# Norm, scale and turn at the stage seams worked by halves of the columns

## The diff under test

In the last half slot of a token block the six matmuls of columns 0 to 511 go first and signal their end, then those of columns 512 to 1023. The sums, squares, additions and scalings of the norm are made in two passes of 512 columns, each of which waits for, and signals, its own half; the totals of both halves are added where they are used. The eight transposes of a turn go in the order of the columns, four for each half, and each four wait for their half. In `take`, VectorE scales pairs 0 and 1 (before: 0 and 2), ScalarE pairs 2 and 3 (before: 1 and 3), and ScalarE's order is changed with it. The other call sites change their counts alike.

```diff
     def turned_pair(self, stage, tb, p, k):
 
-        bank, at = TURN_BANK[stage] + 2 * tb + p % 2, (p // 2) * S + k * P
+        bank, at = TURN_BANK[stage] + 2 * tb + p // 2, (p % 2) * S + k * P
         return self.ps[:, bank, at:at + P]
...
+SIDES = (slice(0, 512), slice(512, 1024))
+
+
+def side_done(c, tb, side, seam, name):
+
+    if tb == NT - 1 and side == 1:
+        return c.sig("w_used"), c.at[name] + 1
+    return c.sig("side_done"), 3 * (seam - 1) + 2 * tb + side + 1
...
         pe.wait_ge(sig("w_lo"), s + 1)
-        for k in range(2):
-            for xpart, wpart, side in ((0, hi, 0), (0, hi, 1), (0, lo, 0), (0, lo, 1), (1, hi, 0), (1, hi, 1)):
-                w = wpart[:, h, k * D + side * 512:k * D + side * 512 + 512]
-                last = pe.matmul(ps[:, base + 2 * tb + side, :], xs[:, k0 + k, xpart, tok], w,
-                                 start=first and k == 0 and xpart == 0 and wpart is hi,
-                                 stop=final and k == 1 and xpart == 1, skip_group_check=True)
+        parts = [(k, xpart, wpart, side) for k in range(2) for xpart, wpart, side in
+                 ((0, hi, 0), (0, hi, 1), (0, lo, 0), (0, lo, 1), (1, hi, 0), (1, hi, 1))]
+        if final:
+            parts.sort(key=lambda part: part[3])
+        for n, (k, xpart, wpart, side) in enumerate(parts):
+            w = wpart[:, h, k * D + side * 512:k * D + side * 512 + 512]
+            last = pe.matmul(ps[:, base + 2 * tb + side, :], xs[:, k0 + k, xpart, tok], w,
+                             start=first and k == 0 and xpart == 0 and wpart is hi,
+                             stop=final and k == 1 and xpart == 1, skip_group_check=True)
+            if final and n == 5:
+                last.then_inc(sig("side_done"), 1)
         if tb == NT - 1:
             last.then_inc(sig("w_used"), 1)
         elif final:
-            last.then_inc(sig("block0_done"), 1)
+            last.then_inc(sig("side_done"), 1)
...
-    def turn(stage, source, tb):
-        for first in range(2):
-            for p in (first, first + 2):
+    def turn(stage, source, tb, ready, value):
+
+        for side in range(2):
+            pe.wait_ge(sig(ready), value + side)
+            for p in (2 * side, 2 * side + 1):
                 for k in range(2):
                     feature = (2 * p + k) * P
                     tr = pe.transpose(c.turned_pair(stage, tb, p, k), source[:, feature:feature + P], c.ident[:, :])
...
-    pe.wait_ge(sig("normed"), 3)
-    turn(FFN0, c.scr[0], 0)
+    turn(FFN0, c.scr[0], 0, "normed", 5)
     t_half("w_out256", 0, xs_b, 2, 1, False, True)
 
-    first_slots(("gate0.0", "up0.0", "gate0.1"), (4, 6, 0), c.x_of[0], FFN0, "normed", 4, c.scr[1])
+    first_slots(("gate0.0", "up0.0", "gate0.1"), (4, 6, 0), c.x_of[0], FFN0, "normed", 7, c.scr[1])
     feed_forward(0)
     down_half(0, TURNS - 3, 0)
...
         dst, tok = xs[TAKE_TO[stage]], slice(tb * P, tb * P + P)
 
         def scaled(p):
-            act.wait_ge(sig("turned"), 4 * TURN_OF[stage] + 2 * tb + 2)
             for k in range(2):
                 scale, shift = c.modulation(stage, 2 * p + k)
                 src = c.turned_pair(stage, tb, p, k)
@@ -770,16 +778,13 @@
             act.activation(dst[:, 2 * p:2 * p + 2, 0, tok], c.pairs[:, p, :, :], ACT.Copy).then_inc(sig("take_hi"), 1)
 
         half_free(("take", stage, tb))
-        made = scaled(1)
-        act.wait_ge(sig("take_tmp"), 2 * (2 * stage + tb) + 1)
-        high_part(0)
-        step(made)
-        high_part(1)
-        made = scaled(3)
-        act.wait_ge(sig("take_tmp"), 2 * (2 * stage + tb) + 2)
-        high_part(2)
-        step(made)
-        high_part(3)
+        for p in range(2):
+            act.wait_ge(sig("take_tmp"), 2 * (2 * stage + tb) + p + 1)
+            high_part(p)
+        act.wait_ge(sig("turned"), 4 * TURN_OF[stage] + 2 * tb + 2)
+        for p in (2, 3):
+            step(scaled(p))
+            high_part(p)
...
-    def block_done(tb, held, name):
-
-        if tb == 0:
-            act.wait_ge(sig("block0_done"), held)
-        else:
-            act.wait_ge(sig("w_used"), at[name] + 1)
-
-    def rms_squares(tb, held, name):
-        block_done(tb, held, name)
-        mean_square(c.scr[tb], c.tokens_out(0)[tb], c.stats[:, tb:tb + 1])
+    def rms_squares(tb, seam, name):
+        for side, part in enumerate(SIDES):
+            act.wait_ge(*side_done(c, tb, side, seam, name))
+            made = act.activation(c.scr[tb][:, part], c.tokens_out(0)[tb][:, part], ACT.Square, scale=1.0 / 32,
+                                  accum_out=c.stats[:, 8 * side + tb:8 * side + tb + 1])
+        made.then_inc(sig("squares"), 1)
 
     def normed_squares(tb, added):
-        act.wait_ge(sig("x_added"), added)
-        mean_square(c.scr[tb], c.x_res[:, tb, :], c.stats[:, 4 + tb:5 + tb])
+        for side, part in enumerate(SIDES):
+            act.wait_ge(sig("x_added"), added + side)
+            made = act.activation(c.scr[tb][:, part], c.x_res[:, tb, part], ACT.Square, scale=1.0 / 32,
+                                  accum_out=c.stats[:, 4 + 6 * side + tb:5 + 6 * side + tb])
+        made.then_inc(sig("squares"), 1)
 
     def ln_squares(stage, tb):
-        total, minus_mean, sq, r, shift = c.norm_pieces(tb)
+        total, minus_mean, sq, r, shift, more = c.norm_pieces(tb)
         act.wait_ge(sig("ln_mean"), 2 * stage + tb + 1)
...
-        scaled(0)
-        scaled(2)
+        for p in range(2):
+            scaled(p)
         for p in range(4):
             low_part(p)
 
@@ -1210,33 +1214,39 @@
     def add_rms(tb, rstd, gain):
 
         dve.wait_ge(sig("rstd"), rstd)
-        step(dve.scalar_tensor_tensor(c.scr[tb], c.tokens_out(0)[tb], c.stats[:, 2 + tb:3 + tb], gain, ALU.mult, ALU.mult))
-        dve.tensor_tensor(c.x_res[:, tb, :], c.x_res[:, tb, :], c.scr[tb], ALU.add).then_inc(sig("x_added"), 1)
+        for part in SIDES:
+            mark(dve.scalar_tensor_tensor(c.scr[tb][:, part], c.tokens_out(0)[tb][:, part], c.stats[:, 2 + tb:3 + tb], gain[:, part], ALU.mult, ALU.mult))
+        for side, part in enumerate(SIDES):
+            dve.wait_ge(sig("dve_step"), steps[0] - 1 + side)
+            dve.tensor_tensor(c.x_res[:, tb, part], c.x_res[:, tb, part], c.scr[tb][:, part], ALU.add).then_inc(sig("x_added"), 1)
 
     def pre_norm(tb, rstd):
         dve.wait_ge(sig("rstd"), rstd)
-        dve.tensor_scalar(c.scr[tb], c.x_res[:, tb, :], c.stats[:, 6 + tb:7 + tb], None, ALU.mult).then_inc(sig("normed"), 1)
-
-    def ln_sum(stage, tb, held, name):
-
-        total, minus_mean, sq, r, shift = c.norm_pieces(tb)
+        for part in SIDES:
+            dve.tensor_scalar(c.scr[tb][:, part], c.x_res[:, tb, part], c.stats[:, 6 + tb:7 + tb], None, ALU.mult).then_inc(sig("normed"), 1)
+
+    def ln_sum(stage, tb, seam, name):
+
+        total, minus_mean, sq, r, shift, more = c.norm_pieces(tb)
         if stage:
             dve.wait_ge(sig("residual"), 4 * stage)
         if tb == 0:
             dve.wait_ge(sig("row1_landed"), 16 * (stage + 1))
-            dve.wait_ge(sig("block0_done"), held)
-        else:
-            dve.wait_ge(sig("w_used"), at[name] + 1)
-        step(dve.tensor_tensor(c.scr[tb], c.tokens_out(0)[tb], c.row_gain[1], ALU.mult))
-        step(dve.scalar_tensor_tensor(c.scr[tb], c.x_res[:, tb, :], DEEPNORM_ALPHA, c.scr[tb], ALU.mult, ALU.add, accum_out=total))
-        dve.tensor_scalar(minus_mean, total, -1.0 / (32 * D), None, ALU.mult).then_inc(sig("ln_mean"), 1)
+        for side, part in enumerate(SIDES):
+            dve.wait_ge(*side_done(c, tb, side, seam, name))
+            step(dve.tensor_tensor(c.scr[tb][:, part], c.tokens_out(0)[tb][:, part], c.row_gain[1][:, part], ALU.mult))
+            mark(dve.scalar_tensor_tensor(c.scr[tb][:, part], c.x_res[:, tb, part], DEEPNORM_ALPHA, c.scr[tb][:, part], ALU.mult, ALU.add,
+                                          accum_out=(total, more)[side]))
+        settle()
+        dve.tensor_scalar(minus_mean, total, more, -1.0 / (32 * D), ALU.add, ALU.mult).then_inc(sig("ln_mean"), 1)
 
     def ln_scale(stage, tb, rstd):
-        total, minus_mean, sq, r, shift = c.norm_pieces(tb)
+        total, minus_mean, sq, r, shift, more = c.norm_pieces(tb)
         dve.wait_ge(sig("rstd"), rstd)
         dve.wait_ge(sig("ln_mean"), 2 * stage + tb + 1)
         step(dve.scalar_tensor_tensor(shift, minus_mean, 32.0, r, ALU.mult, ALU.mult))
-        dve.tensor_scalar(c.scr[tb], c.scr[tb], r, shift, ALU.mult, ALU.add).then_inc(sig("normed"), 1)
+        for part in SIDES:
+            dve.tensor_scalar(c.scr[tb][:, part], c.scr[tb][:, part], r, shift, ALU.mult, ALU.add).then_inc(sig("normed"), 1)
...
-    def rstd(dst, mean_square, eps):
-        step(pool.tensor_scalar(dst, mean_square, eps, None, ALU.add))
+    def rstd(dst, mean_square, eps, more=None):
+        if more is None:
+            step(pool.tensor_scalar(dst, mean_square, eps, None, ALU.add))
+        else:
```

(41 more changed lines are left out.)

## What the kernel has to compute

```python
def first_block(x, ...):
    h = rms_norm(x, pre_mix_norm[l])
    mix = hybrid_mixer(h, w_in[l], ...)
    x = x + rms_norm(mix @ w_out[l], post_mix_norm[l])
    h = rms_norm(x, pre_ffn_norm[l])
    f = (jax.nn.silu(h @ w_ffn_gate[l]) * (h @ w_ffn_up[l])) @ w_ffn_down[l]
    x = x + rms_norm(f, post_ffn_norm[l])
...
def second_block(x, c, ...):
    for l in range(DEPTH_2):
        h = modulate(x, sh1, sc1)
        y = ... # l = 0: short_conv_mixer, l = 1: forgetting attention on shared k, v
        x = layer_norm(DEEPNORM_ALPHA * x + g1[:, None, :] * y, ln1_g[l], ln1_b[l])
        h = modulate(x, sh2, sc2)
        y = swiglu(h, ffn_w_gate[l], ffn_w_up[l], ffn_w_down[l])
        x = layer_norm(DEEPNORM_ALPHA * x + g2[:, None, :] * y, ln2_g[l], ln2_b[l])
```

## Baseline

| | |
|---|---|
| median of three runs | 1004.93 us |
| the profiled execution's own time | 1003.65 us |
| its span | 1002.4 us |
| TensorE matmul busy | 917.2 us (92%) |
| VectorE busy | 758.7 us (76%) |
| ScalarE busy | 488.2 us (49%) |
| GpSimd busy | 79.8 us (8%) |
| mean granted TensorE clock | 0.966 of full speed |
| chain that ended last | PE 63%, DVE 15%, ACT 9%, DMA 6%, issue 5%, POOL 1% |

### Profiler output for the unedited kernel

One profiled execution on the slowest core, in us unless ns is written; L12 is line 12 of the kernel. 1 busy time (PEld: TensorE's weight loads), 2 busy tenths in 40 slices (PEclk: granted clock), 3 DMA queues, 4 the chain that ended last, 5 costly groups with the idle time before them and its releaser, 6 DMA issues.

```text
span 1002.4 us, 12593 instructions
## 1 busy us (share of the span) xinstructions
PE 917.2 (92%) x5016; PEld 780.5 (78%) x5016; DVE 758.7 (76%) x989; ACT 488.2 (49%) x636; POOL 79.8 (8%) x147
## 2 busy tenths in 40 slices
PE   3989767899999999998899999998999889999996
PEld 3878546888888879887888888777776688888885
DVE  5576587698888779986699887886968778666565
ACT  4464634454544555345444443566555364444451
POOL 1000430110000010001100000011000010000000
PEclk8889888899999999998999999999999999999998
DMA  8627243788889869663889998326555866866521
GB/s 297 210 85 252 84 147 126 266 307 330 302 325 272 234 186 364 237 225 100 299 306 324 319 319 300 128 89 227 188 204 197 296 248 211 242 199 227 194 84 43
DMA packets 128202, 225.40 MB, mean 225 GB/s; under 512 B 4864, under 2 KB 105488, under 8 KB 120848
## 3 DMA queue, kind: packets, MB, share of 16 engines
q1 hardware_dynamic: 117184, 156.31, 47.2%
q0 software_dynamic: 10496, 67.65, 18.6%
q10 hardware_dynamic: 464, 0.63, 0.2%
HBM read 223.52 MB, written 1.06 MB: 224 GB/s over the span
## 4 chain that ended last, share of the span: by engine, by line
PE 63%; DVE 15%; ACT 9%; DMA 6%; issue 5%; POOL 1%; SPq 0%; ACTq 0%; DVEq 0%
PE ps L363 26%; PE ps L393 17%; PE ps L362 11%; DVE lo L1148 4%; ACT hi L748 3%; DMA landing<-in_ada 3%; PE ps L379 2%; DVE landing L1196 2%; PE ps L365 2%; PE ps L414 1%; DMA gate_rows<-ada_cols 1%; DMA landing<-in_w_in 1%; DMA landing<-in_attn_w_q 1%; PE ps L381 1%; PE ps L431 1%
## 5 line engine op out<-in xcount | busy, mean ns | idle before, releaser
L1148 DVE TENSOR_TENSOR lo<-landing,hi 128x2048 fp32r<-128x2048 f32 x148 | 336.5, 2288 | 66.2 <-ACT hi L748 66.1
L363 PE MATMUL ps<-xs_a,hi 128*128 128x512 f32 x952 | 332.8, 399 | 9.1 <-DVE lo L1148 6.4
L748 ACT ACTIVATE hi<-landing 128x2048 fp32r<-128x2048 f32 x148 | 279.6, 1907 | 24.3 <-DMA landing<-in_w_in 16.1
L362 PE MATMUL ps<-xs_a,lo 128*128 128x256 f32 x833 | 233.1, 280 | 0.0
L363 PEld LDWEIGHTS ps<-xs_a,hi 128*128 128x128 f32 x952 | 173.3, 189 | 45.5 <-issue 7.9
L362 PEld LDWEIGHTS ps<-xs_a,lo 128*128 128x128 f32 x833 | 157.9, 190 | 5.4
L393 PE MATMUL ps<-hi,xs_b 128*128 128x512 f32 x480 | 139.0, 403 | 13.2 <-DVE xs_b L1278 5.0
L1196 DVE SCALAR_TENSOR_TENSOR landing<-landing,work 128x1024 f32<-128x1024 f32 x112 | 132.4, 1219 | 10.7 <-DMA landing<-in_ada 10.7
L363 PE MATMUL ps<-xs_b,hi 128*128 128x512 f32 x368 | 127.9, 397 | 2.8 <-DVE lo L1148 1.4
L393 PEld LDWEIGHTS ps<-hi,xs_b 128*128 128x128 f32 x480 | 92.8, 195 | 34.6 <-issue 6.2
L362 PE MATMUL ps<-xs_b,lo 128*128 128x256 f32 x322 | 89.8, 279 | 0.0
(11 more groups left out here) (253 smaller groups left out, 1047.9 us busy)
## 6 DMA issues: line engine op xcount, KB each, us to landing
landing<-in_ada POOLq DMA_DIRECT2D x56, 1024.0 KB, 5.4
landing<-in_ffn_w_gate SPq DMA_DIRECT2D x22, 1024.0 KB, 6.2
landing<-in_ffn_w_up SPq DMA_DIRECT2D x22, 1024.0 KB, 6.5
landing<-in_ffn_w_down SPq DMA_DIRECT2D x22, 1024.0 KB, 5.4
landing<-in_w_in SPq DMA_DIRECT2D x12, 1024.0 KB, 5.7
landing<-in_conv_w_in SPq DMA_DIRECT2D x12, 1024.0 KB, 6.6
landing<-in_w_ffn_gate SPq DMA_DIRECT2D x11, 1024.0 KB, 6.4
landing<-in_w_ffn_up SPq DMA_DIRECT2D x11, 1024.0 KB, 6.5
```

The lines of the kernel that those rows point to most:

```text
L362: pe.matmul(out[:, 0:S], lo[:, h, w], xs[:, k, 0, :], start=False, stop=False)
L363: last = pe.matmul(out, hi[:, h, w], xs[:, k, :, :].rearrange("p a n -> p (a n)"), start=(k == 0), stop=(k == KB - 1))
L748: act.activation(c.hi[:, n % NHL, :], c.raw[:, place, :], ACT.Copy).then_inc(sig("w_hi"), 1)
L1148: dve.tensor_tensor(c.lo[:, h, :], c.raw[:, place, :], c.hi[:, h, :].bitcast(F32), ALU.subtract).then_inc(sig("w_lo"), 1)
```

## On the chip

The kernel now needs 1.2% more time.

| | before | after |
|---|---|---|
| median on the same chip | 1003.80 us (6 runs, 1002.16 to 1005.65) | 1015.26 us (6 runs, 1013.20 to 1019.25) |
| ratio | 1 | 1.0116, 95% interval 1.0093 to 1.0138 |
| profiled execution's own time | 1003.65 us | 1019.25 us |
| its span | 1002.4 us | 1017.9 us |
| mean granted TensorE clock | 0.966 | 0.956 |

The change makes the kernel 11.5 us slower. The profiled execution after is the slowest of its six, so its trace overstates the loss by about 4 us; the size of the loss is read from the medians, and the trace is read for the places. The mean granted clock of the six is 0.956 to 0.967, and the profiled one has the lowest.

The account below looks back on a forecast made before the run. TensorE, busy 92% of the span, waits at seams for norms, a path running through VectorE. Terms -0.8 (tail) + 1.0 (layer-norm seams) - 0.5 (RMS) + 1.0 (start) + 1.5 (attention), about +2 us, gave 1006.8 us, 8 in 10 between 1002.5 and 1010.5.

Parts of the forecast that it names:

- ScalarE's new order in the take: In the take, ScalarE waits for both VectorE pairs, then scales and rounds two pairs in turn, lengthening the take's path.
- the attention stage: Four takes there hold back ScalarE's weight copy and with it the next 10.22 us landing: about +1.5 us.
- the two RMS seams: At the RMS seams the change gains some 0.5 us together.
- The longer take: On the take's path, 0.8 us of scaling and about 0.3 us of extra hand-overs are added.
- The plain layer-norm seams: The two plain layer-norm seams lose some 0.5 us each, entered in the sum as +1.0 us.
- The start: At the kernel's start the change loses about 1 us.
- the tail: At the kernel's end, the first half done early and half-width passes of 0.7 us save about 0.8 us.
- an earlier turn at every seam: At a seam, the turn starts some 0.4 us earlier once half the scaling is done; block 0's head start is about 0.9 us net.
- 0.4 us for each layer-norm sum: Splitting the passes into halves adds 0.4 us to each layer-norm sum.

## Looking back

### Why the prediction was wrong

The forecast was 1006.8 us, with 1010.5 us as the upper bound; it came to 1015.26 us. The direction was right, and so was the mechanism named for it, ScalarE's new order in the take (the step in which ScalarE and VectorE scale, round and split a block's turned columns). What failed is its price: about +2 us were forecast for the whole kernel, with 1.5 of them in the attention stage, which lost 3 to 4, and with the two RMS seams as a gain, which they were not.

**The main cause.** In the change's take ScalarE no longer scales its first pair of columns while VectorE is still busy; it rounds VectorE's two pairs first and then scales and rounds its own two, one after the other. That lengthens a take at a layer-norm seam from 3.20 to 4.48 us, up to the next block's sum. The new take alone (this order, the pairs' new assignment and the turn's order), put into the kernel before, took the time to 1015.85 us (ratio 1.0123, 1.0088 to 1.0159), as much as the whole change (1.0116); the changed kernel with nothing altered but ScalarE's scalings moved ahead of its roundings took 1005.20 us (1.0026, 1.0006 to 1.0046). So some 0.9% of the 1.16%, about nine of the 11.5 us, hang on when one engine does its scaling. The time is lost mostly as waiting: what TensorE waits for the low parts of weights and for the taken columns is 14.3 us before, 23.3 us with the new take alone, 24.0 us in the change and 15.0 us with the scalings ahead. With the new take alone the matmuls are busy only 2.7 us longer (919.9 against 917.2), in a span 10.6 us longer.

The Trainium skill, "Trainium Architecture — The Big Picture", section "Inside one NeuronCore", says that each engine has an instruction stream of its own and that the engines synchronize only through semaphores. The rows agree: ScalarE stands 3.35 us for VectorE's first pair, and for about the last 1.9 us of them the turned columns that it could scale were already there.

**The longer take, forecast as 0.8 us of scaling and about 0.3 us of hand-overs.** Nearly right: 1.28 us.

**The attention stage, forecast as +1.5 us.** The mis-sized term. The forecast named the chain, four takes that hold back a weight copy and the landing behind it, without a working for its 1.5 us. With ScalarE late in the four takes of that stage alone the kernel lost 0.32% more than with ScalarE ahead everywhere, and with it ahead there alone it lost 0.37% less than the full change: 3 to 4 us. The weight copy of the first key slot stands behind all four takes in ScalarE's order; four times the 1.28 us measured for one take would be 5.1 us, an estimate, and through the stage the lag grows by 3.9 to 5.2 us in the profiled executions of the three kernels that scale late there, by 0.1 to 0.7 in the three that scale ahead. TensorE waited 4.4 us for that slot, after 2.3 us before. The clock fell as well: between the same two weight copies on either side of the stage the granted clock is 1.00 in the kernel before and 0.95 after, and the same matmuls are busy 101.20 us instead of 97.81. All three kernels that scale late there show a lower clock (0.95 to 0.97) and the three that scale ahead 1.00; but with the old take and turn, which does not scale late, it was 0.98, so that the longer waits brought it down is likely and not shown.

**The two RMS seams, forecast as a gain of 0.5 us together.** At the first, into the first feed-forward, the time follows ScalarE's order: between the same two weight copies the three kernels with halves and ScalarE ahead there need 1.3 to 1.8 us less than the kernel before, the change 0.7 us more and the new take alone 1.2 us more. The halves with the old take need 0.2 us less. The clock goes along, 0.84 in the kernel before, 0.80 in the change and 0.88 in the three, so that what the halves gain there is not shown apart from it. At the second, into the convolution, the sign was wrong: the change needs 2.7 us more and the new take alone 2.4, but the three kernels with ScalarE ahead need 2.1 us more as well, and the halves with the old take and turn only 0.3. So most of this loss is not ScalarE's order. It goes with the clock: granted 1.00 in the kernel before and with the old take and turn, 0.94 with the new take alone and with ScalarE ahead, where the same matmuls are busy 24.16 and 23.88 us instead of 22.00. Whether the pairs' assignment and the turn's order bring it on is not settled; no kernel has them apart. The forecast had no term for the clock.

**The plain layer-norm seams, forecast as +0.5 us each.** Not confirmed. From the seam into the second feed-forward to that stage's steady part the lag grows by 2.2 us in the change, by 0.1 with the new take alone, and falls by 0.6 in a kernel that has the change's instructions up to there: single executions part by more than the term.

**The start, forecast as +1 us.** The second weight copy starts 1.9 us later after and 2.0 us with the new take alone, where the two first takes follow each other, and 0.3 us later with ScalarE ahead. The place is right, the size doubled. By the first feed-forward the change is 3.3 us behind the kernel before and the change with ScalarE ahead 2.5 us in front of it; up to there the matmuls of the first are busy 203.9 us and those of the second 198.4, at 0.89 and 0.92 of the clock, so how much of these 5.8 us is ScalarE's order and how much the one execution's clock stays open.

**The gains, forecast as 0.8 us at the tail and an earlier turn at every seam.** The tail came, 1.0 us. The rest did not show in the time: with all the halves but the old take and turn the kernel took 1005.89 us (1.0032, 1.0006 to 1.0057), and with the halves, the earlier turn and ScalarE ahead 1005.20 us (1.0026), both above the kernel before, not a microsecond or more below it. The forecast itself had seen one half of why: block 1's sum starts behind the take of block 0 and cannot use its early signal. The other half is the price, forecast as 0.4 us for each layer-norm sum: it takes 2.79 us from its first product to the mean instead of 2.52, 0.27 us more, since a product of 512 columns is 0.69 us and one of 1024 is 1.22, so that a split adds about 0.16 us each time (2 x 0.69 - 1.22). With the sums whole again where VectorE comes late, and ScalarE ahead, the time was 1004.90 us (1.0007, 0.9992 to 1.0023); this fits, but does not part from 1.0026.

The Trainium skill, "Vector Engine (DVE) Microarchitecture Reference", section 5.2, gives about 75 ns of fixed cost for each instruction after queue overlap, measured on integer streams with the instructions back to back. This case's durations give about twice that, 0.16 us for a product, and the two splits of a sum cost 0.27 us together; for these passes the measurement decides.

**What stays open.** The lag grows by 2 to 5 us around the last layer-norm seam in all seven other traces, the one with the halves and the old take included (2.2 us). In the one profiled execution of the kernel before, TensorE kept the full clock there (1.00 from 811 to 815 us); in the change with ScalarE ahead it had 0.77 in the four microseconds after block 1's turn. Between the same two weight copies around that seam the clock is 1.00 in the kernel before and 0.93 to 0.98 in the seven others. Whether that is a cost of the halves or the luck of that one profile isn't settled, for the new take with whole passes shows 2.3 us there too. It may be part of the 0.3% that the halves cost without the take.

### What to carry to other kernels

When two engines share a short stage and one of them is known to come late to it, let the other do its independent share first: an engine works in order here, and a wait put ahead of work that is ready is paid by whatever stands behind that stage, wherever nothing else comes later. Splitting passes by halves pays where the engine that receives the early signal is free to use it, here shown at the kernel's end alone; elsewhere it adds the fixed cost of each pass. In a forecast, count a delay on a chain once for each hand-over that the chain goes through (four takes ahead of one weight copy here). And before a loss in one stretch is put down to an edit, look at the same stretch in a kernel without it: the loss at the convolution stayed when the late scaling was gone.

### What was not expected of the hardware

Stretches with nothing changed in their matmuls were granted different clocks: around the seam into the convolution 1.00 in the kernel before and 0.94 in the kernel with the new take alone, where 159 matmuls were busy 24.16 us instead of 22.00. Executions of the same instructions part by several microseconds too, and the clock goes with it: the kernel before ran from 999.95 us (mean granted clock 0.977) to 1006.70 us (0.960) on one chip, and the full change and the kernel that differs from it only in the attention stage stand 8.4 and 4.7 us behind the kernel before in the second feed-forward, ahead of any difference between them. Yet the mean clock is not what parts the kernels: its median over the runs is 0.968 with the new take alone, at 1015.85 us, and 0.966 with ScalarE ahead, at 1005.20 us.
